# Expert rows of a gated expert layer: the dot, the activation, the diagonal and the weighted sum made row by row, with both table rows gathered one behind the other

## The chip, the cores and the metric

The kernel runs as one program on one core of a Trainium2 chip. The core has five engines that run beside each other and wait for each other by semaphores: TensorE (PE, matrix products), VectorE (DVE), ScalarE (ACT), GpSimd (POOL, which here issues the gathers) and SyncE (SP, which here issues the loads of weights and the stores). Sixteen DMA engines move data between the memory and the core. The metric is the device time of one execution in microseconds (us), the median of several runs.

## What is computed

The kernel computes three layers of a network for 256 tokens of width 1024: an mLSTM block, a spatial gating block, and a third block with sparse attention, a convolution and, at its end, a layer of experts (`peer`) and an embedding layer. Only the last two are touched by the change:

```python
def peer(h, w_query, sub_keys, expert_u, expert_v):
    q = (h @ w_query).reshape(B, S, PEER_HEADS, 2, PEER_HALF)
    sc = jnp.einsum('bshcd,hckd->bshck', q, sub_keys)
    sv, si = lax.top_k(sc, PEER_TOPK)
    ...
    top_s, top_j = lax.top_k(cand_s, PEER_TOPK)
    eidx = jnp.take_along_axis(cand_i, top_j, axis=-1)
    gate = jax.nn.softmax(top_s.astype(jnp.float32), axis=-1).astype(h.dtype)
    ...
        u = expert_u[et]
        v = expert_v[et]
        act = jax.nn.gelu(jnp.einsum('tnd,td->tn', u, xt)) * gt
        return jnp.einsum('tn,tnd->td', act, v)
```

Each token picks 16 experts for each of 8 heads, so 128 experts. For each of them a row `u` of 1024 numbers is read from one table and dotted with the token, the dot goes through gelu and is multiplied by its gate, and a row `v` of a second table is added to the token's sum with that weight. Behind it stands `x + sigmoid(h3 @ w_ple_gate) * (p @ w_ple_proj)`.

## The kernel before

The 256 tokens are two tiles `t` of 128, one token on each of the 128 partitions. One **gather** reads, by an indirect DMA with the indices `eidx[:, t, n]`, one row of 4 KB for each partition, 512 KB in all. There are 2 tiles x 128 selections x 2 tables = 512 gathers. POOL issues them all, in one list `GATHERS`, and has nothing else to do in that time.

The work is cut into 8 **steps** `q` of 32 selections (two heads): steps 0 to 3 are tile 0, steps 4 to 7 tile 1. In the list step 0 has its 32 `u` rows alone; from then on a `u` row of step q and a `v` row of step q-1 alternate; the last 32 gathers are the `v` rows of step 7 alone. The rows land in 16 buffers (`GBUF`), used in turn. Gather g waits until the row of gather g-16 has been used: a `u` row by DVE's dot (semaphore `row_read`), a `v` row by PE's sum (`row_summed`). The buffers lie in four tiles, so in the trace a gather is named after its table and one of `mod`, `late`, `arena`, `ybuf`.

- **DVE** makes the dots (`expert_dot`, L2271), one instruction for a row. In between it chooses the experts of the next step, in three parts (`choose`, before the dots 0, 8 and 16 of a step): part 0 takes the 16 best of four score rows (`key_top`), part 1 forms and searches the pairs, part 2 works out the indices `eidx`. At the end of a step `expert_weights` (L2285) normalises 32 gates and multiplies them by 32 gelus. In the last step DVE also sums every second `v` row (`expert_sum`).
- **ACT** makes one gelu of 32 dots a step (`expert_gelu`, L830) and then one diagonal matrix for each `v` row (`spread`, L842), eight of which (`DIAGS`) can be ahead of PE.
- **PE** multiplies the diagonal with the row (`sum_row`, L1445, two products of 512 columns, four records in the trace), accumulating in `M`. Before the first of them it makes all eight `peer_q` products (the four of the second half, L907 with 256 columns, called query 4 to 7 here) and the eight blocks of scores (`sub_scores`, L1376), which all go through `M`.
- **SP** keeps a ring of four 1 MB weight buffers filled. The last eight loads are `peer_q` 4 to 7 and `ple` 0 to 3; each waits until PE releases the buffer four places before.
- Before the first dot DVE runs `first_heads`: it chooses the experts of head 0, writes the inputs of both tiles to `G` (`expert_input`, two instructions a tile, L2166), and chooses those of head 1.

Of the kernel before, what the change touches and what calls it, by code (L numbers as in the profile page):

```python
# [12 lines left out]
P = 128  # L13
TOK = 256
TT = TOK // P
D = 1024
# [22 lines left out]
GBUF = 16  # L39
# [4 lines left out]
DIAGS = 8  # L44

# [67 lines left out]
def signal(name, i):  # L113
# [7 lines left out]
    if name in SPLIT:  # L121
# [5 lines left out]
GATHERS = [(kind, q // SLICES, q % SLICES * SLICE + n) for step in range(STEPS + 1) for n in range(SLICE)  # L127
           for kind, q in ((0, step), (1, step - 1)) if 0 <= q < STEPS]
PLACE = {row: g for g, row in enumerate(GATHERS)}


def by_pe(row):

    kind, t, n = row
    return kind == 1 and not (t == TT - 1 and n >= NSEL - SLICE and n % 2 == 0)


READ = [sum(not by_pe(row) for row in GATHERS[:g + 1]) for g in range(len(GATHERS))]
SUMMED = [sum(by_pe(row) for row in GATHERS[:g + 1]) for g in range(len(GATHERS))]


def row_used(row):

    g = PLACE[row]
    return ("row_summed", SUMMED[g]) if by_pe(row) else ("row_read", READ[g])

# [29 lines left out]
def build(nc, A, out):  # L176
    with ExitStack() as ctx:
# [141 lines left out]
        fgrow = carve(modf, 4352, (D,))  # L319
# [29 lines left out]
        rowbufs = [carve(buf, 512 * k, (2, 512)) for buf, n in ((modf, 8), (late, 16)) for k in range(0, n, 2)]  # L349
        rowbufs += [carve(arena, 10240 + k, (2, 512)) for k in (0, D)]  # L350
        rowbufs += [ybuf[:, t, :].rearrange("p (a n) -> p a n", a=2) for t in range(TT)]
        diags = cB
        eqc = carve(modf, 4096, (H, PK, PK))
# [22 lines left out]
        MP = M[:, :, :].rearrange("p b (j n) -> p b j n", n=P)  # L376

# [64 lines left out]
        def _(pool):  # L442
# [65 lines left out]
            for g, row in enumerate(GATHERS):  # L508
                kind, t, n = row
                if (kind, t, n) == (0, 0, PK):  # L510
                    pool.wait_ge(sem("eidx_ready"), 2)
                elif kind == 0 and n % SLICE == 0:
                    pool.wait_ge(sem("eidx_ready"), t * SLICES + n // SLICE + 1 + (t + n > 0))
                if g >= GBUF:
                    what, count = row_used(GATHERS[g - GBUF])
                    pool.wait_ge(sem(what), count)
                j = g % GBUF
                nc.gpsimd.indirect_dma_start(  # L518
                    out=rowbufs[j].rearrange("p a n -> p (a n)"), out_offset=None, in_=(A["peer_u"], A["peer_v"])[kind],
                    in_offset=bass.IndirectOffsetOnAxis(ap=eidx[:, t, n:n + 1], axis=0),  # L520
                ).then_inc(sem(f"row{j}"), 16)
# [3 lines left out]
        def _(act):  # L525
# [287 lines left out]
            def sub_scores(q):  # L813
                t, s = divmod(q, SLICES)
                j = 2 * (q == 0)
                act.wait_ge(m_ready, SPARE0["psc"] + q + 1)
                act.wait_ge(sem("norm_rstd"), 6)
                nc.scalar.activation(psc[t][:, 4 * s + j:4 * s + 4, :], M8[:, j:4, :], ACT.Copy,
                                     scale=rstd[:, t:t + 1]).then_inc(m_free, 1)
# [6 lines left out]
            def expert_gelu(q):  # L826
                t, s = divmod(q, SLICES)
                act.wait_ge(sem("row_read"), READ[PLACE[0, t, (s + 1) * SLICE - 1]])
                n = slice(s * SLICE, (s + 1) * SLICE)
                nc.scalar.activation(actv[:, t, n], dots[:, t, n], ACT.Gelu_apprx_tanh).then_inc(sem("gelu"), 1)  # L830

            def spread(q, first=0, last=SLICE):

                t, s = divmod(q, SLICES)
                act.wait_ge(sem("weighted"), q + 1)
                for n in range(s * SLICE + first, s * SLICE + last):
                    if not by_pe((1, t, n)):
                        continue
                    k = SUMMED[PLACE[1, t, n]] - 1
                    if k >= DIAGS:  # L840
                        act.wait_ge(sem("row_summed"), k - DIAGS + 1)
                    nc.scalar.activation(diags[:, k % DIAGS, :], ident, ACT.Copy,  # L842
                                         scale=actv[:, t, n:n + 1]).then_inc(sem("diag_made"), 1)
# [8 lines left out]
            def embed_sigmoid(t):  # L852

                act.wait_ge(sem("norm_rstd"), 7 + t)
                for nb in range(2):
                    act.wait_ge(sem("ple_gate"), 2 * t + nb + 1)
                    nc.scalar.activation(sig[:, t, nb * 512:(nb + 1) * 512], T[:, nb, :],
# [3 lines left out]
            for e in range(STEPS):  # L861
                queries(e)
                if e in (0, 1):
                    sub_scores(e)
                elif e == 3:
                    gate_exp(0)
                elif e == 5:
                    gate_exp(1)
                elif e in (6, 7):
                    sub_scores(e - 4)  # L870
            for q in range(SLICES, STEPS):
                if q == 6:
                    expert_gelu(0)
                sub_scores(q)
            for q in range(STEPS):
                if 0 < q < STEPS - 1:
                    gate_exp(q + 1)
                if q:
                    expert_gelu(q)
                if q == SLICES:  # L880
                    spread(q, 0, DIAGS)
# [1549 lines left out]
```

## Time and profile before

| | us |
|---|---|
| median of 3 runs | 1746.34 |
| lowest and highest run | 1743.38, 1747.05 |
| span of the profiled execution | 1737.8 |
| stretch of the gathers, first issue to last landing | 1039.9 to 1713.2 |

The span is the stretch in which the engines work; the time of a run also holds what lies around it, here about 8.5 us. In the profile a DMA has an issue on its queue and a landing. Times in the rows are microseconds from the start of the span. A matmul's end is modelled, so a busy PE isn't PE at its peak, and a wait for several semaphores is put down to the one that came last.

### The profile page before, as it was taken

The numbers are of one execution on the slowest core, as the hardware profiler recorded it, in microseconds if no ns is written. First come the engines' busy times: TensorE is split into PE (matmuls) and PEld (weight loads), VectorE is DVE, ScalarE is ACT, GpSimd is POOL, SyncE is SP. The second block draws the span as 40 slices with busy tenths as digits, with TensorE's granted clock in tenths as the row PEclk, the third lists the DMA queues.
The fourth block names the chain that finished last, engine by engine and source line by source line (L and its number), as shares of the span: only waits on it lengthen the run. The fifth ranks groups of instructions, "written<-read, shape, count | busy, mean of one in ns | idle before, by whom it ended". The sixth has DMA issues, their size and how long they took to land.

```text
span 1737.8 us, 19925 instructions
## 1 busy us (share of the span) xinstructions
PE 1538.9 (89%) x7927; PEld 1092.0 (63%) x7927; DVE 1062.2 (61%) x1838; ACT 514.3 (30%) x686; POOL 507.4 (29%) x557
## 2 busy tenths in 40 slices
PE   4989999999999999998999899677777778887787
PEld 4868799888987899878887488322222223442234
DVE  3354765546368655444698658967675767675453
ACT  3340344434433445333513221221111221212111
POOL 3000000000000000000000006677777777777770
PEclk8999999999999999998999999699999999999999
DMA  9676755557566555554432349999999999999993
GB/s 372 228 265 254 271 191 176 187 194 262 200 229 254 186 181 185 188 187 158 161 136 87 101 172 406 417 418 417 418 418 418 417 418 418 418 418 418 418 419 144
DMA packets 115061, 487.76 MB, mean 281 GB/s; under 512 B 12248, under 2 KB 12400, under 8 KB 98592
## 3 DMA queue, kind: packets, MB, share of 16 engines
q0 software_dynamic: 77376, 283.15, 40.3%
q1 hardware_dynamic: 37600, 203.44, 33.0%
q8 instruction: 57, 0.93, 0.2%
q14 instruction: 28, 0.23, 0.0%
HBM read 485.48 MB, written 1.06 MB: 280 GB/s over the span
## 4 chain that ended last, share of the span: by engine, by line
PE 50%; DMA 21%; DVE 14%; POOL 9%; issue 4%; ACT 1%; SPq 0%; POOLq 0%; DVEq 0%; ACTq 0%
PE G L907 21%; PE G L917 19%; DMA ybuf<-in_peer_u,mod 5%; POOL late L518 4%; DMA mod<-in_peer_v,mod 3%; DMA late<-in_peer_v,mod 3%; DMA ybuf<-in_peer_v,mod 2%; POOL mod L518 2%; PE M L1445 2%; DMA ring<-in_wpack 2%; DVE wlo L1533 2%; DMA late<-in_peer_u,mod 2%; DMA mod<-in_peer_u,mod 1%; POOL arena L518 1%; DMA late<-in_wpack 1%
## 5 line engine op out<-in xcount | busy, mean ns | idle before, releaser
L1533 DVE TENSOR_TENSOR wlo<-ring,whi 128x2048 fp32r<-128x2048 f32 x120 | 275.0, 2291 | 287.6 <-ACT whi L540 287.2
L540 ACT ACTIVATE whi<-ring 128x2048 fp32r<-128x2048 f32 x120 | 229.4, 1912 | 359.1 <-PE G L917 174.6
L1445 PE MATMUL M<-late,cB 128*128 128x512 f32 x480 | 234.5, 615 | 51.5 <-DMA late<-in_peer_v,mod 51.5
L2271 DVE SCALAR_TENSOR_TENSOR late<-late,G 128x1024 f32<-128x1024 f32 x128 | 154.3, 1218 | 92.4 <-DMA late<-in_peer_u,mod 92.3
L1445 PEld LDWEIGHTS M<-late,cB 128*128 128x128 f32 x480 | 82.7, 189 | 201.3 <-DMA late<-in_peer_v,mod 136.8
L842 ACT ACTIVATE cB<-consts,mod 128x128 f32<-128x128 f32 x240 | 90.2, 398 | 364.9 <-PE M L1445 361.2
L1445 PE MATMUL M<-mod,cB 128*128 128x512 f32 x240 | 119.6, 624 | 31.2 <-DMA mod<-in_peer_v,mod 28.6
L518 POOL DMA_INDIRECT late<-in_peer_u,mod x128 | 121.8, 952 | 40.8 <-issue 36.3
L518 POOL DMA_INDIRECT late<-in_peer_v,mod x128 | 120.3, 940 | 39.5 <-issue 27.5
L1445 PEld LDWEIGHTS M<-mod,cB 128*128 128x128 f32 x240 | 41.9, 192 | 106.5 <-DMA mod<-in_peer_v,mod 71.4
L907 PE MATMUL G<-hTh,whi 128*128 128x256 f32 x760 | 108.8, 287 | 0.0
L907 PE MATMUL G<-hTl,whi 128*128 128x256 f32 x760 | 108.3, 286 | 0.0
L907 PE MATMUL G<-hTh,wlo 128*128 128x256 f32 x760 | 107.6, 285 | 0.0
L907 PEld LDWEIGHTS G<-hTh,whi 128*128 128x128 f32 x760 | 99.8, 195 | 0.1
L907 PEld LDWEIGHTS G<-hTl,whi 128*128 128x128 f32 x760 | 99.6, 195 | 0.0
L907 PEld LDWEIGHTS G<-hTh,wlo 128*128 128x128 f32 x760 | 99.0, 194 | 0.0
L2271 DVE SCALAR_TENSOR_TENSOR mod<-mod,G 128x1024 f32<-128x1024 f32 x64 | 76.2, 1218 | 26.5 <-DMA mod<-in_peer_u,mod 26.1
L917 PE MATMUL G<-whi,fl 128*128 128x512 f32 x320 | 87.6, 395 | 2.2 <-DVE wlo L1533 1.3
L917 PE MATMUL G<-whi,fh 128*128 128x512 f32 x320 | 87.4, 395 | 0.0
L444 POOL DMA_DIRECT2D arena<-in_norm_g x4 | 2.1, 537 | 264.8 <-DVE arena L1824 133.7
L917 PE MATMUL G<-whi,hTh 128*128 128x512 f32 x240 | 68.3, 407 | 11.2 <-DVE mod L1585 6.9
L518 POOL DMA_INDIRECT mod<-in_peer_u,mod x64 | 60.6, 947 | 48.3 <-DVE mod L2229 16.0
(392 smaller groups left out, 2468.6 us busy)
## 6 DMA issues: line engine op xcount, KB each, us to landing
ring<-in_wpack SPq DMA_DIRECT2D x188, 1024.0 KB, 5.5
late<-in_wpack SPq DMA_DIRECT2D x4, 1024.0 KB, 20.6
mod<-in_ada_b POOLq DMA_DIRECT2D x4, 512.0 KB, 9.7
arena<-in_norm_g POOLq DMA_DIRECT2D x4, 512.0 KB, 8.8
late<-in_peer_u,mod POOLq DMA_INDIRECT x128, 14.0
late<-in_peer_v,mod POOLq DMA_INDIRECT x128, 14.0
xs<-in_x SPq DMA_DIRECT2D x1, 1024.0 KB, 13.1
arena<-in_wsT POOLq DMA_DIRECT2D x1, 1024.0 KB, 7.3
```

Source lines behind the costliest of these rows:

```text
L444: pool.dma_start(dst, src).then_inc(sem(name), 16)
L518: nc.gpsimd.indirect_dma_start(out=rowbufs[j].rearrange("p a n -> p (a n)"), out_offset=None, in_=(A["peer_u"], A["peer_v"])[kind], in_off ...
L540: nc.scalar.activation(whi[:, q % 2, :], ring[:, raw % RING, :], ACT.Copy).then_inc(hi_done, 1)
L842: nc.scalar.activation(diags[:, k % DIAGS, :], ident, ACT.Copy, scale=actv[:, t, n:n + 1]).then_inc(sem("diag_made"), 1)
L907: ins = nc.tensor.matmul(dst, lhs(k), rhs(k), start=(first and k == 0), stop=(last and k == DC - 1))
L917: ins = nc.tensor.matmul(dst, lhs(t, k0 + k), w[:, :, k, :], start=(first and n + k == 0), stop=(last and n == 2 and k == 3))
L1445: ins = nc.tensor.matmul(M[:, nb, :], diags[:, k % DIAGS, :], rowbufs[g % GBUF][:, nb, :], start=(n == 0), stop=(n == NSEL - 1))
L1533: V.tensor_tensor(wlo[:, q % 2, :], ring[:, raw % RING, :], whi[:, q % 2, :].bitcast(F32), ALU.subtract).then_inc(raw_free[raw % RING], 1)
L2271: V.scalar_tensor_tensor(out=row, in0=row, scalar=1.0, in1=G[:, t, :, :], op0=ALU.mult, op1=ALU.mult, accum_out=dots[:, t, n:n + 1]).then_ ...
```

## The change

The list of gathers goes. A **pair** p (0 to 255) is now the unit: POOL gathers the `u` row of pair p and right behind it the `v` row of the same selection. There are 8 pair buffers (`PBUF`), in the same 16 places. The `u` half is free again when DVE has made dot p, the `v` half when PE has made sum p. So sum p-8 must be over before `v` row p is issued, and sum p itself needs dot p.

- ACT does for each pair, in `weigh`: gelu of one dot (128x1), its product with the gate (128x1), and the diagonal, each waiting for the one before. DVE makes only the gates of a step (`expert_gates`), before its first pair.
- PE sums every row (tile 0 in `M`, tile 1 in `T`). Queries 4 to 7 stand before the sums 4, 8, 12 and 16, the scores 2 to 7 before the sums 14, 18, 20, 22, 24 and 26, and they are written to a half of `G` instead of `M`. ACT's copies of them stand before the `weigh` of the same pair.
- `expert_input(1)` moves behind dot 117, since scores use that half of `G` before it. `choose` stands before the dots 2, 8 and 14 of a step.

```diff
-GBUF = 16
+PBUF = 8
...
+FORE = {4: 4, 8: 5, 12: 6, 16: 7}
+SCORES = {14: 2, 18: 3, 20: 4, 22: 5, 24: 6, 26: 7}
...
+            for p in range(PAIRS):
+                t, n = divmod(p, NSEL)
+                if p == PK:
                     pool.wait_ge(sem("eidx_ready"), 2)
...
+                j = p % PBUF
+                for k, (done, name, table) in enumerate((("row_read", "pair", "peer_u"), ("row_summed", "value", "peer_v"))):
+                    if p >= PBUF:
+                        pool.wait_ge(sem(done), p - PBUF + 1)
+                    nc.gpsimd.indirect_dma_start(
...
+            def weigh(p):
+
+                t, n = divmod(p, NSEL)
+                a = actv[:, t, n:n + 1]
+                act.wait_ge(sem("row_read"), p + 1)
+                link(nc.scalar.activation(a, dots[:, t, n:n + 1], ACT.Gelu_apprx_tanh))
+                if n % SLICE == 0:
+                    act.wait_ge(sem("gate_made"), p // SLICE + 1)
+                link(nc.scalar.activation(a, a, ACT.Copy, scale=gateT[:, t, n:n + 1]))
+                if p >= DIAGS:
+                    act.wait_ge(sem("row_summed"), p - DIAGS + 1)
+                nc.scalar.activation(diags[:, p % DIAGS, :], ident, ACT.Copy, scale=a).then_inc(sem("diag_made"), 1)
...
+            for p in range(PAIRS):
+                if p in FORE:
+                    queries(FORE[p])
+                if p in SCORES:
+                    sub_scores(SCORES[p])
+                if p % SLICE == 24 and p // SLICE + 1 < STEPS:
+                    gate_exp(p // SLICE + 1)
...
+            for p in range(PAIRS):
+                if p in FORE:
+                    later_query(FORE[p])
+                if p in SCORES:
+                    sub_scores(SCORES[p])
...
+                sum_row(p)
...
-                        for t in range(TT):
-                            expert_input(t)
+                        expert_input(0)
...
+            expert_gates(0)
+            for p in range(PAIRS):
+                q, n = divmod(p, SLICE)
+                if q + 1 < STEPS:
+                    if n in (2, 8, 14):
+                        choose(q + 1, n // 6)
+                    elif n == 28:
+                        expert_gates(q + 1)
```

On PE, from the second block of scores to the first row sums, the kernel before has this order (`T<-hT,ring` are queries, `M<-arena` scores, `cB` the diagonals):

```order
793 L1376 MATMUL M<-arena 128x128 x4
794 L907 MATMUL T<-hT,ring 128x128 x48
795 L907 MATMUL T<-hT,ring 128x256 x48
796 L1376 MATMUL M<-arena 128x128 x4
797 L907 MATMUL T<-hT,ring 128x256 x16
798 L1376 MATMUL M<-arena 128x128 x20
799 L1445 MATMUL M<-mod,cB 128x512 x4
800 L1445 MATMUL M<-late,cB 128x512 x8
```

The changed kernel has at the same place (L875 are its queries, L1345 its scores, L1410 its row sums):

```order
793 L1345 MATMUL G<-arena 128x128 x4
794 L875 MATMUL T<-hT,ring 128x128 x48
795 L1410 MATMUL M<-mod,cB 128x512 x4
796 L1410 MATMUL M<-late,cB 128x512 x4
797 L875 MATMUL T<-hT,ring 128x256 x16
798 L1410 MATMUL M<-late,cB 128x512 x4
799 L1410 MATMUL M<-arena,cB 128x512 x2
800 L1410 MATMUL M<-ybuf,cB 128x512 x2
801 L875 MATMUL T<-hT,ring 128x256 x16
802 L1410 MATMUL M<-mod,cB 128x512 x4
803 L1410 MATMUL M<-late,cB 128x512 x4
804 L875 MATMUL T<-hT,ring 128x256 x16
```

The queries of 16 products and the scores of four, which all stood ahead of the first sum, now stand between the sums, the first query behind four of them.

On ACT, at the start of the expert rows, before (L810 copies queries, L818 scores, L824 is the exponential of the gates, L830 the gelu, L842 the diagonal):

```order
201 L810 ACTIVATE arena<-T 128x4x128 x2
202 L824 ACT_TABLE_LOAD
203 L824 ACTIVATE mod<-mod 128x32
204 L810 ACTIVATE arena<-T 128x512 x2
205 L824 ACTIVATE mod<-mod 128x32
206 L810 ACTIVATE arena<-T 128x512
...
211 L830 ACT_TABLE_LOAD
212 L830 ACTIVATE mod<-mod 128x32
213 L818 ACTIVATE late<-M,small 128x512 x2
214 L842 ACTIVATE cB<-consts,mod 128x128 x32
```

and after the change (L794 copies queries, L816 is the gelu, L819 the gate's product, L822 the diagonal):

```order
201 L794 ACTIVATE arena<-T 128x4x128 x2
202 L809 ACT_TABLE_LOAD
203 L809 ACTIVATE mod<-mod 128x32
204 L816 ACT_TABLE_LOAD
205 L816 ACTIVATE mod<-mod 128x1
206 L819 ACTIVATE mod<-mod 128x1
207 L822 ACTIVATE cB<-consts,mod 128x128
...
214 L816 ACTIVATE mod<-mod 128x1
215 L819 ACTIVATE mod<-mod 128x1
216 L822 ACTIVATE cB<-consts,mod 128x128
217 L794 ACTIVATE arena<-T 128x512
218 L816 ACTIVATE mod<-mod 128x1
```

One gelu for 32 rows has become one for each row, and the copy of query 4 stands between the diagonals of rows 3 and 4.

## Rows read from the trace of the kernel before

**Rows 1.** The page: DMA share and GB/s in 40 equal slices of the span.

```profile
DMA  9676755557566555554432349999999999999993
GB/s 372 228 265 254 271 191 176 187 194 262 200 229 254 186 181 185 188 187 158 161 136 87 101 172 406 417 418 417 418 418 418 417 418 418 418 418 418 418 419 144
```

**Rows 2.** Busy time by stretch: start:end, length, engines (instructions), clock, DMA share, GB/s.

```profile
1044.00:1113.00 69.00, 50.15 (x271) 44.68 (x270) 64.24 (x189) 12.33 (x24) 42.93 (x45) 0.80 1.02 413
1113.00:1200.00 87.00, 70.97 (x145) 25.43 (x144) 59.98 (x143) 17.66 (x44) 64.16 (x68) 0.98 1.03 418
1200.00:1450.00 250.00, 197.51 (x403) 68.45 (x403) 165.67 (x396) 48.73 (x114) 186.25 (x197) 1.00 1.03 418
1450.00:1708.00 258.00, 215.66 (x491) 85.48 (x489) 155.09 (x303) 45.87 (x110) 188.04 (x199) 1.00 1.02 417
```

**Rows 3.** POOL's timeline: start, duration, what, idle before and releaser; first and last gathers.

```profile
1039.89 1.27 POOL L518 DMA_INDIRECT mod<-in_peer_u,mod  x1 [15.99 <-DVE mod L2229]
...
1091.51 0.94 POOL L518 DMA_INDIRECT mod<-in_peer_u,mod  x1 [6.12 <-DVE mod L2271]
...
1696.94 0.94 POOL L518 DMA_INDIRECT ybuf<-in_peer_v,mod  x1 [0.30 <-issue]
1698.19 0.94 POOL L518 DMA_INDIRECT ybuf<-in_peer_v,mod  x1 [0.31 <-PE M L1445]
```

**Rows 4.** The line of the gathers: landing after issue; and the last SP loads, 1020 to 1120.

```profile
DMA to landing us min/median/max: 4.6/14.0/26.0
...
ring<-in_wpack SPq DMA_DIRECT2D x8, 1024.0 KB, 8.0
```

**Rows 5.** The chain that ended last: start, duration, what; its last part.

```profile
1698.19 14.99 DMA ybuf<-in_peer_v,mod
1713.18 0.04 issue
1713.23 2.00 PE M L1445 x4
```

**Rows 6.** PE's timeline: scores, a query, row sums at either clock, and v row 18.

```profile
1074.98 1.05 PE L1376 MATMUL M<-arena 128*128 128x128 f32 x8
1075.87 7.07 PE L907 MATMUL T<-hT,ring 128*128 128x256 f32 x32
...
1112.05 5.69 PE L1445 MATMUL M<-mod,cB 128*128 128x512 f32 x8 [1.16 <-ACT cB L842]
1117.58 7.03 PE L1445 MATMUL M<-late,cB 128*128 128x512 f32 x16
...
1153.73 1.99 PE L1445 MATMUL M<-late,cB 128*128 128x512 f32 x4 [0.46 <-DMA late<-in_peer_v,mod]
```

**Rows 7.** PE by stretch: start:end, length, busy (records), clock, DMA share, GB/s.

```profile
1082.00:1084.00 2.00, 0.94 (x5) 1.00 0.99 397
1084.00:1085.00 1.00, 0.00 (x0) 1.00 1.05 418
1085.00:1086.00 1.00, 0.00 (x0) 0.70 1.01 406
1086.00:1087.00 1.00, 0.00 (x0) 0.50 1.01 410
...
1094.00:1100.00 6.00, 4.09 (x16) 0.50 1.03 423
...
1115.00:1116.00 1.00, 1.00 (x2) 0.50 1.08 434
1116.00:1118.00 2.00, 2.00 (x5) 0.97 1.00 404
```

**Rows 8.** ACT's timeline: copies of a query and of scores, table load, exponential, one diagonal.

```profile
1054.46 0.60 ACT L810 ACTIVATE arena<-T 128x512 f32<-128x512 f32 x1 [6.55 <-PE T L907]
1055.07 1.28 ACT L824 ACT_TABLE_LOAD   x1
1056.37 0.23 ACT L824 ACTIVATE mod<-mod 128x32 f32<-128x32 f32 x1
...
1093.57 0.69 ACT L818 ACTIVATE arena<-M,small 128x512 f32<-128x512 f32 x1 [2.16 <-PE M L1376]
...
1124.64 0.40 ACT L842 ACTIVATE cB<-consts,mod 128x128 f32<-128x128 f32 x1 [1.31 <-PE M L1445]
```

**Rows 9.** DVE's timeline: input of the tiles, part 0 of a choice, the first dots.

```profile
1039.53 3.14 DVE L2166 SCALAR_TENSOR_TENSOR G<-xs,small,mod 128x512 f32<-128x512 f32 x4
...
1052.30 0.87 DVE L2178 MAX8 mod<-arena 128x8 f32<-128x128 f32 x4
...
1057.10 1.22 DVE L2271 SCALAR_TENSOR_TENSOR mod<-mod,G 128x1024 f32<-128x1024 f32 x1
1058.25 0.08 DVE L2271 DVE_READ_ACCUMULATOR mod<-mod,G 128x1 f32 x1
1058.25 1.22 DVE L2271 SCALAR_TENSOR_TENSOR mod<-mod,G 128x1024 f32<-128x1024 f32 x1
```

More of the change, by code:

```diff
@@ L124, in signal @@
     return f"raw_free{h % RING}", h // RING + 1
[L127 to L145, printed above, removed]
+FORE = {4: 4, 8: 5, 12: 6, 16: 7}
+SCORES = {14: 2, 18: 3, 20: 4, 22: 5, 24: 6, 26: 7}
 CROSSED = (0, 2, 1, 3)
@@ L507, in _ @@
             load(wproj, A["w_ple_proj"], "l_proj")
-            for g, row in enumerate(GATHERS):
-                kind, t, n = row
-                if (kind, t, n) == (0, 0, PK):
+            for p in range(PAIRS):
+                t, n = divmod(p, NSEL)
+                if p == PK:
                     pool.wait_ge(sem("eidx_ready"), 2)
[L512 to L521, printed above, removed]
+                elif n % SLICE == 0:
+                    pool.wait_ge(sem("eidx_ready"), p // SLICE + 1 + (p > 0))
+                j = p % PBUF
[3 more added lines that the diff above has]
+                    nc.gpsimd.indirect_dma_start(
+                        out=rowbufs[j][:, k, :, :].rearrange("p a n -> p (a n)"), out_offset=None, in_=A[table],
+                        in_offset=bass.IndirectOffsetOnAxis(ap=eidx[:, t, n:n + 1], axis=0),
+                    ).then_inc(sem(f"{name}{j}"), 16)
         @block.scalar
@@ L824, in gate_exp @@
                 nc.scalar.activation(v, v, ACT.Exp).then_inc(sem("gate_exp"), 1)
[L826 to L843, printed above, removed]
+            def weigh(p):
[9 more added lines that the diff above has]
+                nc.scalar.activation(diags[:, p % DIAGS, :], ident, ACT.Copy, scale=a).then_inc(sem("diag_made"), 1)
             def embed_square(t):
@@ L1427, in _, with later_query @@
                         sub_scores(1)
-            for e in range(4, STEPS):
+            def later_query(e):
                 bank_read(e)
@@ L1432, in _, with sum_row @@
                 release(ins, e)
-                if e >= 6:
-                    sub_scores(e - 4)
-            for q in range(SLICES, STEPS):
-                sub_scores(q)
-            def sum_row(t, n):
-                g = PLACE[1, t, n]
-                k = SUMMED[g] - 1
-                pe.wait_ge(sem(f"row{g % GBUF}"), 16 * (g // GBUF + 1))
-                pe.wait_ge(sem("diag_made"), k + 1)
+            def sum_row(p):
+                t, n = divmod(p, NSEL)
+                pe.wait_ge(sem("diag_made"), p + 1)
+                pe.wait_ge(sem(f"value{p % PBUF}"), 16 * (p // PBUF + 1))
                 for nb in range(2):
-                    ins = nc.tensor.matmul(M[:, nb, :], diags[:, k % DIAGS, :], rowbufs[g % GBUF][:, nb, :],
+                    ins = nc.tensor.matmul((M, T)[t][:, nb, :], diags[:, p % DIAGS, :], rowbufs[p % PBUF][:, 1, nb, :],
                                            start=(n == 0), stop=(n == NSEL - 1))
```

157 lines of the change are left out of this document (58 added, 99 removed).

## The prediction

> **What bounds the kernel now.** Read the slices of the page first. From slice 24 on, which begins at 1043 us, the DMA engines are busy at 418 GB/s to the end of the gathers, and nowhere before [rows 1]. The stretches say the same for all four parts of that time: a DMA share of 1.02 to 1.03, while DVE is busy 66% of the time from 1200 to 1450, ACT 19%, and PE about 79%, a figure to distrust since it is modelled [rows 2]. So the transfers set the pace. POOL is not far behind them: it issues a gather every 1.24 us (1698.19 less 1696.94, [rows 3]), where 524 KB at 418 GB/s take 1.25 us.
>
> Then look at how POOL waits. It waits for DVE up to 6.12 us at a time [rows 3], and the DMA share doesn't move. A gather lands 14.0 us after its issue in the median, and 4.6 us where nothing is queued ahead [rows 4]. The 9 us between are a backlog, and it covers the waits. The eight 1 MB loads of the weights, 20 us of transfer at 418 GB/s, run in the early part of it [rows 4] and help to fill it. The last gather is issued at 1698.19 and lands at 1713.18, then one row sum of 2.00 us and the embedding's tail follow [rows 3, 5].
>
> What follows for any change of order: the bytes stay, so **nothing can be won while the engines never idle**. From 1044 to 1713 there is no idle time to take away. The time can grow, by each microsecond in which no gather is queued.
>
> **The change, part by part.** What moves is the condition for issuing a `v` row: sum p-8 must be over, and sum p needs dot p and ACT's three steps. The sums now start early, and queries and scores stand between them. I walk along PE through pairs 0 to 26, up to the last block of scores.
>
> *The start.* The first dot was at 1057.10 [rows 9]. DVE is free 1.57 us earlier, half of the 3.14 us of inputs [rows 9], but now waits for the exponential, which ends at 1056.60 after a table load [rows 8], and makes the gates, some 0.6 us. So the first dot stays at 1057.2. Two dots at a pitch of 1.15 (1058.25 less 1057.10, [rows 9]) end at 1059.5. Then part 0 of the choice, 4.8 us (1057.10 less 1052.30, [rows 9]), which stood ahead of the first dot before. Dots 2 and 3 end at 1065.5 and 1066.6.
>
> *The chain of one pair.* `weigh` is two 128x1 operations and a diagonal of 0.40; the nearest row for the small ones is 0.23 (128x32) [rows 8]; with the hand-overs I take 0.95 us from dot to diagonal. The price of a row on PE at full clock is 7.03/4, less the overlap of the last one: 1.72 us pitch, 2.00 alone [rows 5, 6]. Row 0 runs from 1059.4, rows 2 and 3 end at 1066.4 + 2 x 1.72 = 1069.9.
>
> *Queries and scores.* A query costs PE 6.9 us (7.07 with its overlap, [rows 6]) and a block of scores 0.95 (1.05, [rows 6]). Behind each, PE stands still: ACT must copy it (0.60 or 0.69, [rows 8]) and only then make the next diagonal (0.95), because both stand in ACT's one queue. What waits behind these on PE is the next sum, behind the sum POOL with the next `v` row, and behind that POOL's `u` rows too. So:
>
> - query and four rows, twice (pairs 4 to 11): 2 x (6.9 + 0.6 + 0.95 + 4 x 1.72) = 30.7
> - query and two rows, twice (12, 13 and 16, 17): 2 x (8.45 + 3.44) = 23.8
> - scores and two rows, five times (14, 18, 20, 22, 24): 5 x (0.95 + 0.69 + 0.95 + 3.44) = 30.2
> - at pair 24 the exponential with two table loads: 1.28 + 0.23 + 1.28 = 2.8 [rows 8]
> - scores and row 26: 4.3
>
> Together 91.8 us, so sum 26 ends at 1161.7. Then `v` row 34 may be issued; it is the 70th gather and lands at the earliest 4.6 us later [rows 4], at 1166.3 with the hand-over more like 1166.7. In the kernel before the 70th gather is `v` row 18, and PE begins it as it lands, at 1153.73 [rows 6]. Both have moved the same eight weight loads by then. **The DMA engines lose 13.0 us.**
>
> *The clock.* PE has nothing to do from 1054.4, when ACT takes over the last query ahead of the sums [rows 8], to 1059.4. After it stopped at 1082.9 before, the granted clock was at its full 2.4 GHz (1.00) until 1085, at 0.70 in the next microsecond and then at 1.2 GHz (0.50) until it had worked again from 1112 to 1116 [rows 6, 7]. So rows 0 to 3 and the head of query 4 run at the lower level: a row 2.84 (5.69/2, [rows 6]) for 1.72, two rows behind one another 2.2 us more, and about 1 us for the query: **+3**, with 0 (it doesn't fall) and +6 as ends.
>
> *From pair 27 on.* PE needs 1.72 to 2.00 for a row and DMA brings a pair every 2.5. A choice holds the dots up 4.8 us, and with 0.95 and a row of 2.00 a `v` place comes free 8 us after its landing. The ring holds 16 x 1.25 = 20 us, of which an unqueued gather takes 4.6, so 15.4 are to spare: no further loss, at 0 to +4 if the clock dips after choices. The other 442 gathers took 1713.2 - 1153.7 = 559.5 us, 1.266 each, on the slowest of the engines. With the backlog gone the pace is at best POOL's 1.2415 (0.94 and 0.30, [rows 3]), 548.7 us. I take 559.5, since it is the rate of the full queue itself; the other end is 10.8 less. The 760 more instructions of ACT add about 0.55 us a pair to an engine that is busy 19% [rows 2]: nothing, the 2.5 us of a pair cover them.
>
> *The end.* Before, the last `v` row landed and was summed at once. Now its dot ends as it lands and the 0.95 of ACT lies between: **+1**. DVE's sums of every second row go, and they lay beside PE's: 0.
>
> Sum against the profiled execution: 1737.8 + 13.0 + 3 + 1 = 1754.8. The median stood 8.5 above the span, so **1763.3**.
>
> Two terms can be held against the Trainium skill. The least landing here is 4.6 us [rows 4]; "DMA: Bandwidth & Descriptors" (Anatomy of one DMA, SWDGE path) gives a fixed 2.0 us and the bytes at 436 GB/s, an estimate of 3.2 for 512 KB, by which the loss would be 1.4 us less. The table load is 1.28, and the exponential follows at once [rows 8]; "ScalarE: Activation LUTs" (What ACT_TABLE_LOAD costs) puts a drain of 1.38 us to each, by which pair 24 would cost 2.8 us more. The trace shows no such drain, and I go by it.
>
> **The rivals.**
>
> *Paid back later.* The stall comes as computed, but with no queue the engines keep pace with POOL, whose 1.2415 a gather is less than the 1.266 of before: 17 - 10.8 = +6, 1753. For it: the sixteen engines together move a gather in 1.25 us at 418 GB/s [rows 2]. Against: the slowest engine has never been seen faster.
>
> *A slow clock through the stretch.* The gaps behind each query and each score, 1.6 us, and those behind a choice, up to 4.8, keep PE at 1.2 GHz for about half the rows. Rows cost 1.1 and queries 7 more; a third of the stretch at that level is 9 rows and one query, +17 less the 3 counted: +14, 1777. For it: from 1094 to 1100 PE was busy 4.09 of 6 us, in pieces, and the clock stayed at 0.50 [rows 7]. Against: each query is 7 us without a break, more than the four that did.
>
> *Hidden, within 0.2%.* The hand-overs cost nothing (4 x 1.55 + 6 x 1.64 = 16 us less on PE), so that sum 26 is ready at 1146 and the backlog holds. Then only +1 at the end is left: 1747.
>
> *Faster.* As the last, and the pace is POOL's for the 442 gathers: 1 - 10.8 = -9.8, 1736.5. It decides from the point at which PE reaches sum 26 before 1149, 4.6 us ahead of the landing that it must not delay. Against: the sum needs 46 us for rows, 28 for queries and 6 for scores, 80 before any hand-over, and 1059.4 + 80 is 1140 already, with the choice and the tables still to add.
>
> *It doesn't do what it says.* The order on PE and ACT shows the queries and scores between the sums, so it does; no chance of its own.
>
> **How the numbers follow.** Forecast 0.58, paid back 0.14, slow clock 0.15, hidden 0.08, faster 0.05. The predicted time is that of the forecast, 1763. Its own ends are 0 and +6 for the clock and +4 later: 1760 to 1770. The range reaches to the paid-back case and most of the slow clock: 1751 to 1777. A measurement of this kernel can tell about 0.2% (3.5 us) from no change. Faster by more 0.05, within 0.08, slower 0.87.
>
> **What would show it.** Right: in the stretches from 1090 to 1165 the DMA share falls below 1.0, adding up to 13 to 17 us of idle; POOL's longest waits name PE's row sum; the 70th gather is issued near 1162 to 1165; later landings come 5 to 8 us after issue, not 14; the clock shows 0.50 near 1058 to 1070. Wrong: a DMA share of 1.02 throughout, a later stretch with idle DMA in each step, or an early sum 26. If the steady part idles too, I have mis-sized the slack of the ring.

## The result

The changed kernel takes **1763.99 us** (median of 4 runs, 1760.41 to 1765.79), the kernel before 1746.69 in the same comparison. The ratio is 1.0102, with a 95% interval of 1.0086 to 1.0118: about 18 us slower. The profiled execution has a span of 1758.5 us, 20.7 more than before. It took 1760.41 us, so 1.9 us lie around its span, and in all runs with a listed span it is 1.8 to 2.3. So the profiled execution before, with its span of 1737.8, took about 1740 us (an estimate), less than the quickest of the timed runs. Only about 2 of the 8.5 us between median and span before lie around the span.

### The profile page after: what moved, and what is told of

It is laid out like the page before. It is cut to its first block and busy times, and to the rows that moved or that the text cites. A ratio compares the mean times of both kernels' runs of the same rounds, so it can differ in the third digit from the quotient of the medians.

```text
span 1758.5 us, 20785 instructions
## 1 busy us (share of the span) xinstructions
PE 1563.2 (89%) x7991; PEld 1118.0 (64%) x7991; DVE 1041.0 (59%) x1813; ACT 654.3 (37%) x1210; POOL 506.7 (29%) x557
## 5 line engine op out<-in xcount | busy, mean ns | idle before, releaser
L816 ACT ACTIVATE mod<-mod 128x1 f32<-128x1 f32 x256 | 51.4, 201 | 330.6 <-DVE late L2233 164.1
L1410 PE MATMUL T<-late,cB 128*128 128x512 f32 x256 | 123.4, 624 | 22.4 <-ACT cB L822 22.4
L1410 PE MATMUL M<-late,cB 128*128 128x512 f32 x256 | 121.5, 620 | 21.9 <-ACT cB L822 21.8
L1410 PEld LDWEIGHTS T<-late,cB 128*128 128x128 f32 x256 | 48.3, 196 | 95.2 <-issue 47.7
L875 PE MATMUL G<-hTh,whi 128*128 128x256 f32 x760 | 108.7, 286 | 0.0
L875 PE MATMUL G<-hTl,whi 128*128 128x256 f32 x760 | 108.3, 286 | 0.0
L875 PE MATMUL G<-hTh,wlo 128*128 128x256 f32 x760 | 107.6, 285 | 0.0
L1410 PEld LDWEIGHTS M<-late,cB 128*128 128x128 f32 x256 | 48.5, 196 | 90.9 <-issue 50.5
L822 ACT ACTIVATE cB<-consts,mod 128x128 f32<-128x128 f32 x256 | 102.8, 401 | 8.4
L875 PEld LDWEIGHTS G<-hTh,whi 128*128 128x128 f32 x760 | 99.7, 195 | 0.1
L875 PEld LDWEIGHTS G<-hTl,whi 128*128 128x128 f32 x760 | 99.6, 195 | 0.0
L875 PEld LDWEIGHTS G<-hTh,wlo 128*128 128x128 f32 x760 | 99.1, 194 | 0.0
L1410 PE MATMUL M<-mod,cB 128*128 128x512 f32 x128 | 67.2, 669 | 29.3 <-ACT cB L822 24.2
L1410 PE MATMUL T<-mod,cB 128*128 128x512 f32 x128 | 65.2, 647 | 15.5 <-ACT cB L822 15.5
```

The costliest lines, as they stand in the source:

```text
L816: link(nc.scalar.activation(a, dots[:, t, n:n + 1], ACT.Gelu_apprx_tanh))
L822: nc.scalar.activation(diags[:, p % DIAGS, :], ident, ACT.Copy, scale=a).then_inc(sem("diag_made"), 1)
L875: ins = nc.tensor.matmul(dst, lhs(k), rhs(k), start=(first and k == 0), stop=(last and k == DC - 1))
L1410: ins = nc.tensor.matmul((M, T)[t][:, nb, :], diags[:, p % DIAGS, :], rowbufs[p % PBUF][:, 1, nb, :], start=(n == 0), stop=(n == NSEL - 1))
```

## The profile after

The page's slices show where the time went. DMA share and GB/s in 40 equal slices, after the change:

```profile
DMA  9676755557566555554422459889999999999993
GB/s 373 226 262 249 282 172 189 189 190 258 213 218 252 189 176 183 192 195 145 164 98 106 152 200 420 323 320 417 418 418 418 418 418 418 418 417 419 418 418 147
```

Before, all slices from 24 on stood near 418 [rows 1]. Now slices 25 and 26, about 1099 to 1187 us, have 323 and 320, and those behind them are as they were. So the loss is in one place. The stretches of ten microseconds narrow it (start:end, length, busy PE, PEld, DVE, ACT, POOL with their instructions, granted clock, DMA share, GB/s):

```profile
1110.00:1120.00 10.00, 8.09 (x24) 4.12 (x25) 3.39 (x5) 3.29 (x11) 4.69 (x5) 1.00 0.84 298
1120.00:1130.00 10.00, 8.46 (x36) 6.57 (x35) 3.86 (x8) 2.17 (x7) 2.81 (x3) 1.00 0.85 302
1130.00:1140.00 10.00, 7.83 (x30) 4.30 (x28) 1.23 (x2) 2.76 (x8) 6.01 (x7) 1.00 0.82 278
1140.00:1150.00 10.00, 7.28 (x23) 3.74 (x24) 2.46 (x4) 4.02 (x14) 5.68 (x7) 1.00 0.91 315
1150.00:1160.00 10.00, 5.41 (x15) 2.74 (x14) 5.54 (x12) 5.17 (x10) 3.31 (x4) 0.70 0.79 297
1160.00:1170.00 10.00, 8.37 (x25) 4.16 (x24) 3.98 (x18) 6.25 (x23) 5.99 (x7) 0.96 0.68 225
1170.00:1180.00 10.00, 10.00 (x24) 4.37 (x23) 6.82 (x26) 3.44 (x12) 7.56 (x9) 1.00 0.98 365
1180.00:1200.00 20.00, 16.32 (x32) 6.89 (x31) 14.17 (x35) 7.19 (x24) 15.12 (x17) 0.83 1.03 418
```

Against 418 GB/s the first seven lines lack 120, 116, 140, 103, 121, 193 and 53, together 846/418 x 10 = **20.2 us of empty DMA time**. The span grew by 20.7. Compare [rows 2], where the stretches stand at 413 to 418 GB/s.

Then ask who held the gathers back. POOL's timeline after the change (start, duration, what, idle before and its releaser): the first gather, the `v` rows of pairs 12, 16, 20, 24 and 32, the one of pair 34, and the last.

```profile
1040.34 1.27 POOL L502 DMA_INDIRECT mod<-in_peer_u,mod  x1 [15.98 <-DVE mod L2196]
...
1081.38 0.94 POOL L502 DMA_INDIRECT late<-in_peer_v,mod  x1 [7.48 <-PE M L1410]
...
1096.96 0.94 POOL L502 DMA_INDIRECT mod<-in_peer_v,mod  x1 [5.95 <-PE M L1410]
...
1112.54 0.93 POOL L502 DMA_INDIRECT late<-in_peer_v,mod  x1 [5.95 <-PE M L1410]
...
1130.91 0.94 POOL L502 DMA_INDIRECT mod<-in_peer_v,mod  x1 [7.48 <-PE M L1410]
...
1160.55 0.94 POOL L502 DMA_INDIRECT mod<-in_peer_v,mod  x1 [6.33 <-PE M L1410]
...
1167.14 0.93 POOL L502 DMA_INDIRECT late<-in_peer_v,mod  x1 [1.94 <-PE M L1410]
...
1720.62 0.93 POOL L502 DMA_INDIRECT ybuf<-in_peer_v,mod  x1 [0.30 <-issue]
```

Every long wait now names PE's row sum, where before the longest named DVE [rows 3]. The first two waits shown, at 1081 and 1096, still fall on a full queue: the stretches show no loss before 1110.

PE's timeline in the same place (start, duration, records, idle before and who ended it):

```profile
1070.52 7.07 PE L875 MATMUL T<-hT,ring 128*128 128x256 f32 x32
1079.13 3.70 PE L1410 MATMUL M<-late,cB 128*128 128x512 f32 x8 [1.54 <-ACT cB L822]
...
1113.83 1.05 PE L1345 MATMUL G<-arena 128*128 128x128 f32 x8
1116.51 1.98 PE L1410 MATMUL M<-arena,cB 128*128 128x512 f32 x4 [1.63 <-ACT cB L822]
...
1150.85 1.05 PE L1345 MATMUL G<-arena 128*128 128x128 f32 x8
1156.49 5.87 PE L1410 MATMUL M<-mod,cB 128*128 128x512 f32 x8 [4.59 <-ACT cB L822]
1162.20 1.05 PE L1345 MATMUL G<-arena 128*128 128x128 f32 x8
```

A query and then 1.54 us of standing still, a block of scores and then 1.63, and 4.59 at pair 24. There the clock fell too: rows 24 and 25 took 5.87 us, where two rows at full clock take 3.70. The stretches show it (start:end, length, busy PE, granted clock, DMA share, GB/s; 0.50 is 1.2 GHz):

```profile
1150.00:1154.00 4.00, 1.90 (x11) 1.00 0.97 382
1154.00:1155.00 1.00, 0.00 (x0) 0.54 0.95 287
...
1156.00:1158.00 2.00, 1.50 (x2) 0.50 0.98 381
1158.00:1162.00 4.00, 4.00 (x7) 0.64 0.11 43
```

## The experiments

Runs differ in when their gathers begin: the first was issued between 1039.9 and 1048.2 us in these profiles, with the same edit or without. So the traces are compared from the first gather on. The columns are its start, then, counted from it, the issue of the 70th and of the last gather and the end of the span; then the empty DMA time in the 150 us behind the first 10, and in the 480 after that (418 less the GB/s of each ten microseconds where they are below 418, as above); then the median and the ratio to the kernel before with its interval. The kernel before was timed anew beside each set of runs, with medians from 1743.41 to 1746.69, so between two sets the ratios can be compared, and the medians only within 3 us. The span is that of one execution.

| kernel | first | 70th | last | end | empty | empty later | median | ratio |
|---|---|---|---|---|---|---|---|---|
| before | 1039.9 | 101.1 | 658.3 | 697.9 | 0.4 | 0.6 | 1746.69 | 1 |
| changed | 1040.3 | 126.8 | 680.3 | 718.2 | 20.4 | 0.8 | 1763.99 | 1.0102 (1.0086 to 1.0118) |
| spread | 1048.2 | 98.7 | 661.4 | 699.3 | 0.3 | 1.4 | 1746.13 | 1.0007 (0.9998 to 1.0017) |
| late copy | 1042.9 | 106.3 | 660.0 | 697.8 | 0.7 | 0.6 | 1745.46 | 1.0008 (0.9996 to 1.0020) |
| spread and late copy | 1046.0 | 95.3 | 662.4 | 702.3 | 0.3 | 2.7 | 1746.28 | 1.0009 (0.9996 to 1.0021) |
| long chain | 1042.3 | 142.6 | 700.1 | 741.1 | 36.4 | 3.4 | 1786.32 | 1.0241 (1.0219 to 1.0264) |
| long chain, from pair 28 | 1044.1 | 126.0 | 682.3 | 723.2 | 19.2 | 3.2 | 1769.54 | 1.0150 (1.0133 to 1.0167) |
| PE kept warm, twice | 1042.8 | 126.3 | 679.7 | 717.8 | 19.7 | 0.8 | 1763.86 | 1.0108 (1.0083 to 1.0134) |
| PE kept warm at 24 | 1046.9 | 125.0 | 679.1 | 719.5 | 18.5 | 0.9 | 1764.60 | 1.0122 (1.0105 to 1.0139) |
| late copy, 6 pair buffers | 1042.7 | 111.3 | 676.1 | 710.4 | 5.7 | 8.6 | 1754.95 | 1.0067 (1.0050 to 1.0084) |
| late copy, half v rows | 1043.5 | 106.4 | 662.5 | 693.7 | not counted | | 1739.26 | 0.9970 (0.9956 to 0.9984) |
| before, 12 buffers | 1043.1 | 106.5 | 661.8 | 696.4 | 0.2 | 2.3 | 1741.82 | 0.9985 (0.9975 to 0.9995) |
| before, 12 buffers, again | 1044.1 | 106.3 | 661.6 | 696.1 | 0.1 | 2.2 | 1742.31 | 0.9991 (0.9980 to 1.0002) |
| before, 10 buffers | 1042.6 | 108.8 | 667.1 | 700.8 | 2.8 | 4.1 | 1746.91 | 1.0012 (1.0000 to 1.0024) |

The column "end" holds one thing that no edit was meant to change. Behind the last row sum PE makes 64 products of the embedding. They took 14.1 us in eight of these profiles and 15.5 to 17.1 us in six: long chain 15.8, long chain from pair 28 15.7, PE kept warm at 24 17.1, 6 pair buffers 15.5, both remedies 17.1, 10 buffers 15.6. In the kernel kept warm at 24 the granted clock was 0.62 from 1747 to 1752, in the changed kernel 1.00 from 1742 to 1747:

```profile
1739.77 14.09 PE M L875 x64
...
1744.74 17.08 PE M L875 x64
...
1742.00:1747.00 5.00, 5.00 (x25) 1.00 0.00 0
...
1747.00:1752.00 5.00, 5.00 (x16) 0.62 0.00 0
```

Why the clock was lower there in some profiles stays open. Up to 3 us of the differences in "end" come from it.

### Is it the bunching on PE, or the pair order?

```diff
-FORE = {4: 4, 8: 5, 12: 6, 16: 7}
-SCORES = {14: 2, 18: 3, 20: 4, 22: 5, 24: 6, 26: 7}
+FORE = {4: 4, 14: 5, 34: 6, 44: 7}
+SCORES = {24: 2, 54: 3, 64: 4, 74: 5, 84: 6, 94: 7}
```

> The changed kernel with queries 4 to 7 before the sums 4, 14, 34, 44 and the scores 2 to 7 before the sums 24, 54, 64, 74, 84, 94 (ACT's copies with them), each still ahead of the choice that needs it. All else as in the changed kernel. Theory A (PE's queries and scores, bunched in pairs 4 to 26, delay the sums beyond what the ring of 8 pairs covers): a query is followed by 10 to 20 pairs, in which PE wins back 0.6 to 0.8 us each, so DMA idles 0 to 5 us instead of the 20 of the changed kernel; time 1747 to 1752, the rest of the gap to the kernel before being the 1 us at the end and the first query. Rival B (the pair order itself, sum behind dot behind choice, starves the ring): the time stays at 1760 to 1765, with the idle DMA in each step.

Measured 1746.13 with a ratio of 1.0007. The work is the same, in the same pair order, only further apart, and the empty time is 0.3 us. The weight loads moved apart with it: SP issued the last at 1191.9 in place of 1127.1. Two of them, about 5 us of transfer, come behind the 70th gather, which lands 108.7 us after the first issue and 113.8 in the kernel before. So the two spread kernels can't be compared with the others by this column. The pair order by itself costs nothing that can be measured. Theory A stands, B falls.

### Is it the work on PE, or the hand-overs to ACT?

On ACT alone:

```diff
-                if p in FORE:
-                    queries(FORE[p])
-                if p in SCORES:
-                    sub_scores(SCORES[p])
+                if p - 2 in FORE:
+                    queries(FORE[p - 2])
+                if p - 2 in SCORES:
+                    sub_scores(SCORES[p - 2])
```

> The changed kernel with ACT's copies of the queries 4 to 7 and of the scores 2 to 7 moved two pairs later on ACT, so that the next two diagonals are made while PE is at the query or scores; PE's own order is as in the changed kernel. Theory A (each of the ten hand-overs stops PE 1.55 to 1.63 us, and each of these delays the next gather of a v row): sum 26 comes 10 to 16 us earlier, DMA idles 5 to 10 us instead of 20, time 1749 to 1755. Rival B (only PE's amount of work counts, the hand-overs are hidden by the backlog): unchanged, 1763.

Measured 1745.46, better than expected: with a ratio of 1.0008 (0.9996 to 1.0020) no loss is left that stands clear of the noise, with PE's order untouched. PE's timeline of this kernel at the same place:

```profile
1073.06 7.07 PE L875 MATMUL T<-hT,ring 128*128 128x256 f32 x32
1079.96 3.60 PE L1410 MATMUL M<-late,cB 128*128 128x512 f32 x8
...
1110.94 1.05 PE L1345 MATMUL G<-arena 128*128 128x128 f32 x8
1111.84 1.88 PE L1410 MATMUL M<-arena,cB 128*128 128x512 f32 x4
...
1138.59 1.05 PE L1345 MATMUL G<-arena 128*128 128x128 f32 x8
1139.91 3.70 PE L1410 MATMUL M<-mod,cB 128*128 128x512 f32 x8 [0.27 <-ACT cB L822]
1143.45 1.05 PE L1345 MATMUL G<-arena 128*128 128x128 f32 x8
```

The sums begin as the query ends, and at pair 24 PE waits 0.27 in place of 4.59, since ACT's two table loads now pass while PE is at earlier sums. That takes the clock's fall away with the wait. The 70th gather is issued 20.5 us earlier (106.3 for 126.8). That is what PE no longer waits: four stops of 1.54 us, five of 1.63, 4.3 at pair 24 and 2.2 for the clock, 20.8 together. The expectation of 10 to 16 had left out the table loads at pair 24 and the clock. The gather is still issued 5 us later than before, and this the backlog hides: it lands 113.6 us after the first issue, in the kernel before 113.8.

### A dose of the same

```diff
                 link(nc.scalar.activation(a, dots[:, t, n:n + 1], ACT.Gelu_apprx_tanh))
+                for _ in range(4):
+                    link(nc.scalar.activation(a, a, ACT.Copy))
```

> The changed kernel with four more 128x1 copies of a value onto itself in each weigh, each waiting for the one before; the result is the same. The chain from dot to diagonal grows by 4 x 0.24 = 0.96 us for all 256 pairs. Theory A (the chain counts only where PE stands still for it, at the hand-overs up to pair 26, and once at the end): 10 hand-overs x 0.96 + 0.96 at the end + up to 2 at the start = +11 to +13, time 1775 to 1777, and no idle DMA after pair 40. Rival B (the chain is part of the turn of every v place and the ring has no slack for it): DMA idles after each choice too, 21 choices x 1 us more, 1790 or later.

Measured 1786.32, +22 in the medians and +24 by the ratios (1.0241 for 1.0102), against an expected 11 to 13. The mechanism is that of A (PE's stops behind a query are 2.48 us for 1.54, behind scores 2.57 for 1.63, +0.94 each as computed), and not B's, since the later empty time is 3.4 us, not 21. But it costs more than ten stops. The 70th gather is 15.8 us later, not 10: longer stops let the clock fall more often, as behind query 4 and query 5 and at rows 22 and 23 (5.60 us), but not behind queries 6 and 7, where the stop was 2.48 us too and two rows took 3.78.

```profile
1082.99 5.40 PE L1412 MATMUL M<-late,cB 128*128 128x512 f32 x8 [2.48 <-ACT cB L824]
...
1101.20 5.40 PE L1412 MATMUL M<-mod,cB 128*128 128x512 f32 x8 [2.48 <-ACT cB L824]
```

The two rows behind each took 5.40 us where they had taken 3.70. For the rest the dose was given to pairs from 28 on alone:

```diff
-                for _ in range(4):
+                for _ in range(4 * (p >= 28)):
```

> The changed kernel with the four added 128x1 copies from pair 28 on only. With them in all pairs the time rose by 22 where 11 to 13 were expected; the 70th gather came 15.8 us later. Theory A (up to pair 27 the chain costs 10 hand-overs and the clock dips that longer gaps bring, and after it 6 to 7 us where queries of the embedding, choices and table loads meet near pairs 140 to 180, and 1 at the end): +6 to +8 here, 1770 to 1772. Rival B (the rest came from the early stretch too): +1, 1765.

Measured 1769.54, +5.5 in the medians, +8 by the ratios (1.0150 for 1.0102) and +5.0 from the first gather to the end: around the range of A, and clear of B's +1. 15.8 before pair 28 and 5.0 after it make 20.8 of the 22.9 us that the full dose added from the first gather on; in both profiles 1.6 to 1.7 us of that lie in the 64 products at the end. Most of the empty time behind pair 28 comes at the embedding's products, in the stretch of 1500 to 1550, where ACT's chain, now 1.8 us a row, table loads, a choice and PE's extra work meet. Which of them tips it wasn't tested.

```profile
1450.00:1500.00 50.00, 44.62 (x114) 21.56 (x113) 29.91 (x59) 35.28 (x141) 37.80 (x41) 0.97 1.03 417
1500.00:1550.00 50.00, 40.64 (x101) 19.75 (x100) 37.60 (x97) 33.63 (x133) 35.91 (x39) 0.93 1.01 403
```

### What the clock cost

```diff
+            def warm(dst, n):
+                for _ in range(n):
+                    nc.tensor.matmul(dst, ident, ident, start=True, stop=True)
+
             pe.wait_ge(m_free, SPARE0["psc"] + 1)
+            warm(M[:, 0, 0:P], 20)
             for p in range(PAIRS):
...
+                if p == 24:
+                    warm(T[:, 0, 0:P], 14)
                 sum_row(p)
```

> The changed kernel with 20 products of 128x128 on PE ahead of sum 0 and 14 ahead of sum 24, into accumulators that nobody reads at that time, where PE had stood idle 5.06 and 4.59 us; they take 4.6 and 3.2 us at full clock. Theory A (in both places the granted clock fell to 0.50 and rows 0 to 3, 24 and 25 ran at half speed): the clock stays at 1.00, sums come 2.5 to 3.5 us earlier at either place, time -4 to -6, 1758 to 1760. Rival B (the clock there costs nothing, DMA was behind anyway): unchanged, 1763 to 1764.

Measured 1763.86, no change: the expectation missed. The trace tells why. Row sums 0 and 1 took 3.70 us, not 6.34, but then PE stood idle for the first part of the choice, and the clock fell there instead (first two lines of the changed kernel, then four of this one):

```profile
1059.94 6.34 PE L1410 MATMUL M<-mod,cB 128*128 128x512 f32 x8 [5.06 <-issue]
1066.98 3.70 PE L1410 MATMUL M<-late,cB 128*128 128x512 f32 x8 [0.70 <-ACT cB L822]
...
1057.14 4.63 PE L1445 MATMUL M<-consts 128*128 128x128 f32 x40
1062.31 3.70 PE L1410 MATMUL M<-mod,cB 128*128 128x512 f32 x8 [0.54 <-ACT cB L822]
1069.40 5.40 PE L1410 MATMUL M<-late,cB 128*128 128x512 f32 x8 [3.39 <-ACT cB L822]
1074.64 7.07 PE L875 MATMUL T<-hT,ring 128*128 128x256 f32 x32
```

In the changed kernel the slow rows 0 and 1 filled that wait, and the clock was back for rows 2 and 3. Counted from the first gather, row 2 begins at 26.6 in both, and query 4 at 30.2 there and at 31.9 here. So the added products won nothing at the start and lost 1.7 us, and won 2.2 at pair 24, from its scores to those of pair 26 (9.19 for 11.35). The next kernel has those at pair 24 alone:

```diff
-            warm(M[:, 0, 0:P], 20)
```

> The changed kernel with the 14 products ahead of sum 24 alone, and nothing added ahead of sum 0. In the run with both, rows 0 and 1 became faster but PE then stood idle for part 0 of the choice and rows 2 and 3 ran at half speed instead, while from the scores of pair 24 to the end of row 25 it took 9.19 us in place of 11.35. Theory A (the dip at pair 24 costs 2.2 us of the path to the 70th gather, the one at the start costs nothing): sum 26 comes 2.2 us earlier counted from the first gather, time -1.5 to -2.5 against the changed kernel. Rival B (gathers don't follow sum 26 at all): no change in either.

The 70th gather came 1.8 us earlier and the last 1.2, as theory A has it. The time didn't follow: 1764.60 against 1763.99, where runs of one kernel lie 5 us apart, and the ratios' intervals overlap. In the profiled execution the last dot ends 1.5 us earlier from the first gather (691.1 for 692.6), and the 64 products at the end then take 3.0 us longer. The clock's share at pair 24 is about 2 us on the path to the 70th gather; that it is worth 2 us of time is not shown.

### How much ring the pair order needs

On the kernel with the late copies:

```diff
-PBUF = 8
+PBUF = 6
```

> The kernel with the late copies, and 6 pair buffers in place of 8. The ring then holds 12 x 1.24 = 14.9 us of gathers, of which 4.6 pass to the landing of one that isn't queued: 10.3 are left, where a choice keeps a v place for about 8 us (4.8 of choice, 1 of chain, 2 of sum). Theory A (slack is the ring's length less 4.6): steps after pair 40 don't idle or hardly (0 to 5 us in all), and up to pair 26 the sums hold the gathers back two pairs earlier, 5 us, of which the backlog hides part: 1746 to 1757. Rival B (all 8 are needed in every step): idle DMA after each of the 21 choices, 1770 or later.

Measured 1754.95, inside A's range, +9.5 against the same kernel with 8 (+10 by the ratios). But the share of the later steps is larger than A allowed: 8.6 us empty, not 0 to 5, and again at the embedding's products first:

```profile
1350.00:1400.00 50.00, 40.10 (x82) 15.34 (x81) 30.70 (x58) 20.78 (x63) 37.30 (x40) 0.93 1.02 415
1400.00:1450.00 50.00, 39.21 (x87) 16.67 (x86) 39.68 (x105) 20.86 (x62) 35.59 (x38) 0.90 1.01 400
...
1500.00:1550.00 50.00, 44.17 (x107) 20.74 (x106) 31.76 (x69) 23.37 (x64) 35.01 (x38) 0.93 0.99 385
```

The same cut in the kernel before, where a `v` place waits for no dot:

```diff
-GBUF = 16
+GBUF = 12
```

> The kernel before with 12 row buffers in place of 16, the same cut of the ring as from 8 to 6 pairs, which cost the kernel with the late copies 12.6 us from first gather to end. Theory A (the pair order is what needs the ring, since a v place waits for dot, chain and sum, while before a v place waits for its sum alone and only u places for a choice): the cut costs at most 5 us here, 1744 to 1749. Rival B (any kernel with this pattern of choices needs the 16 places): +10 to +13, 1754 to 1757.

Measured 1741.82, which is not slower at all. So among these two orders only the pair order needs all 16 places, and A stands. The ratio, 0.9985 with its interval below 1, was a surprise; two more runs followed, the same kernel again and one with 10 places.

> The kernel before with 12 row buffers once more, to narrow the ratio of 0.9985 (0.9975 to 0.9995). Theory A (a small true gain at the end of the gathers): 0.998 to 0.9995. Rival B (chance): 0.9995 to 1.001.

> The kernel before with 10 row buffers. With 12 the last gather was issued 3.5 us later, counted from the first, and landed 10.0 in place of 15.0 us after its issue. Theory A (a row landing waits on the slowest of 16 engines; a shorter ring holds the others back to its pace, so the end comes tighter, until a choice of 4.8 us and the dot outlast the slack of 12.4 - 4.6 = 7.8 us, which they don't here): 1740 to 1745, ratio 0.997 to 1.000. Rival B (the queue runs dry at each choice): 21 choices with idle DMA, 1750 or later.

The repetition gave 0.9991 (0.9980 to 1.0002), and 10 places 1.0012 (1.0000 to 1.0024), above the range expected, with 2.8 and 4.1 us empty. In the chain that ended last, the final gather of the kernel with 12 places landed after 10.01 us, where before it took 14.99 [rows 5]:

```profile
1704.94 10.01 DMA late<-in_peer_v,mod
1714.99 2.00 PE M L1445 x4
```

It was issued 3.5 us later and landed 5.0 us sooner after that. That a shorter queue leaves the sixteen engines more even at the end fits this, but was only argued. The gain is between 0 and 0.25%, if it is one. No version that does the whole work beats both kernels by more than that.

### Two bounds that lie close together

On the kernel with the late copies, a table of half the width for the `v` rows, and the row sum reads the same half for both output blocks. The kernel leaves out the second half of every `v` row:

```diff
-                        out=rowbufs[j][:, k, :, :].rearrange("p a n -> p (a n)"), out_offset=None, in_=A[table],
+                        out=rowbufs[j][:, k, :, :].rearrange("p a n -> p (a n)") if k == 0 else rowbufs[j][:, 1, 0, :],
+                        out_offset=None, in_=A[table],
...
-        "peer_u": v["peer_u_2"][0], "peer_v": v["peer_v_2"][0],
+        "peer_u": v["peer_u_2"][0], "peer_v": v["peer_v_2"][0][:, :512],
...
-                    ins = nc.tensor.matmul((M, T)[t][:, nb, :], diags[:, p % DIAGS, :], rowbufs[p % PBUF][:, 1, nb, :],
+                    ins = nc.tensor.matmul((M, T)[t][:, nb, :], diags[:, p % DIAGS, :], rowbufs[p % PBUF][:, 1, 0, :],
```

> The kernel with the late copies, gathering v rows of 512 columns from a table of half the width; both halves of the sum use the same columns, so that half of the reference's sum is left out and a quarter of the gathered bytes is missing. Theory A (POOL's issue of 1.24 us for each gather is a second bound just under DMA's 1.25): only the backlog goes, landings come 5 us after issue, -5 to -13 us against the late copies: 1733 to 1741, with DMA busy about three quarters. Rival B (bytes alone set the time): a quarter of the 642 us of gathers less, 160 us, 1585.

Measured 1739.26, -6.2 (-7 by the ratios, 0.9970 for 1.0008), as A has it. A quarter of the gathered bytes less gives 6 us, since POOL's issue is the next bound:

```profile
1200.00:1450.00 250.00, 198.44 (x414) 78.48 (x414) 169.01 (x401) 101.04 (x312) 189.35 (x200) 0.95 0.92 313
```

200 gathers in 250 us are 1.25 us for each, as before, with 313 GB/s in place of 418. The DMA share falls to 0.92 and not to three quarters, as A had it. In the changed kernel POOL doesn't wait more than 0.3 us for any gather from 1200 to 1450 either, and it issues as many (200). So in this stretch the issue holds the pace as much as the transfers do, and a full DMA share of 1.03 doesn't show that the transfers alone set it. A faster issue wasn't tried.

### Both remedies

> The changed kernel with both remedies, the queries and scores spread over pairs 4 to 94 and ACT's copies two pairs late. Either alone left 0 to 2 us of idle DMA and the time of the kernel before. Theory A (a full DMA queue is the floor, nothing can be won below it): the same again, 1743 to 1747, ratio to the kernel before 0.999 to 1.002. Rival B (the two help each other): 1738 or less.

Measured 1746.28, ratio 1.0009. With the queue full there is nothing left to win by order, as A says. Its profiled span is 4.4 us longer from the first gather on than the kernel before; 3.0 of these are the 64 products at the end.

## Why the prediction was right

The forecast was 1763 and the time is 1763.99, by the mechanism that it named. Its steps, one by one:

- **Nothing can be won by order while the DMA engines never idle.** Three kernels agree: spread, late copies and both end within 0.1% of before. The sentence that the transfers set the pace is too strong, as the half `v` rows showed.
- **The start of the sums.** Row 0 was put at 1059.4; it began at 1059.94 in a run whose first gather was 0.45 us later than before. That row 0 came a little late cost nothing, since row 2 waited for the choice in any case.
- **Queries, scores and hand-overs.** A query with four rows was put at 15.35 us and took 15.58 (1070.52 to 1086.10); a block of scores with two rows was put at 6.03 and took 6.22 (1113.83 to 1120.05). The hand-overs, 0.95 plus the copy, were 1.54 and 1.63. That the hand-overs, and not the work, are what turns the balance was not singled out in the forecast. The rival "hidden" took them as free and came out at 1747, 1 us above the kernel before, and that is what the late copies showed, with a ratio of 1.0008. The two table loads with the exponential, put at 2.8, took 2.84 (1152.64 to 1155.48).
- **The clock, +3, was right in size and wrong in place.** It was put on rows 0 to 3 and the head of query 4. There the loss was nothing, since the slow rows lay in the wait for the choice; by rows 2 and 3 the clock was back (3.70 us for the two). The 2.2 us fell at pair 24, where I had counted the table loads as 2.8 us of waiting but not that the wait of 4.59 would bring the clock down.
- **The 70th gather.** Put at 1162 to 1165, issued at 1167.14, less 0.45 for the later start. The walk was 1 to 2 us short beyond the clock: 0.2 us more in each of the nine groups. The gather then took 5.6 us to land, where 5.0 had been added, and landed at 1172.8: 18.6 us later than before from the first gather on, where 16 with the clock were forecast.
- **The later pace.** I took 1.266 us a gather from landing to landing, 559.5 us for the 442 behind the 70th, and that held: the last landed 560.2 us after the 70th, with 0.8 us empty. "Paid back later" falls. Its price rested on a single spacing of 1.2415 us [rows 3]; POOL issued the 442 gathers in 553.5 us, 1.252 each, with hardly a wait for a buffer. In the kernel before they took 557.2.
- **Landings.** They were forecast at 5 to 8 us from issue once the backlog was gone; the median over all gathers is 8.7, against 14.0 before [rows 4], and 7.7 from 1200 to 1450. The backlog shrank and didn't vanish:

```profile
DMA to landing us min/median/max: 4.3/8.7/16.9
```

- **The slack of the ring.** 15.4 us against 8 was enough for 8 pairs. Where the slack was cut to 10.3, the DMA engines went empty at the embedding's products, so the need is larger than 8 there.
- **The end, +1.** The dot of the last row ends at 1732.95, the diagonal at 1733.94 and the sum begins at 1733.99, so the 0.95 is 1.04. From the last landing on the chain is as described.

That the total came within 0.7 us is luck. The span was put at 1754.8 and is 1758.5, which is 3.7 too little: 0.45 is the later start, 2.6 the landing of the 70th gather, 0.7 the landings behind it. The median was put 8.5 above the span and lies 5.5 above it, 3.0 too much. The two cancel. The mechanism, the place and the rough size of the loss don't rest on that: 17 us were forecast, 17.3 are measured in the medians (15 to 21 by the interval) and 20.3 from the first gather to the end of the profiled executions. Which of the two is nearer stays open, since a single profile may be 3 us off its median.

## What to carry to other kernels

Where the transfers are the bound, count how long each buffer is held, not how busy the engines are. An operation on a half-idle engine can empty the queue if it stands in order between a producer and its consumer. When one engine copies out the results of another and also feeds it, let the copy stand a few items behind the feeding: here two pairs of delay in ACT's queue were worth 16 us by the ratios and 18 in the medians. Walking along the one engine that releases the buffers, group by group, gave the loss within a few microseconds, while the busy shares (PE 79%, ACT 19%) said nothing of it.

## What the runs showed that I had not expected

- Work put into idle PE time to hold the clock moved the fall to the next wait at the start and cost 1.7 us there, with nothing saved; at pair 24 it saved 2.2 us.
- Stops of 2.48 us behind queries 4 and 5 were followed by slow rows (two in 5.40 us), the same stops behind queries 6 and 7 were not (3.78), nor were those of 1.54 us in the changed kernel (3.70).
- The same 64 products at the end took 14.1 us in some profiles and up to 17.1 in others, at a lower granted clock.
- Rows of 2 KB in place of 4 KB for half of the gathers cut the bytes by a quarter, but the DMA share only from 1.03 to 0.92.
- With 12 places in place of 16 the kernel before was not slower, and a gather's median landing fell from 14.0 to 8.5 us.
